# Output products of the last 96 expert blocks in three bf16 passes

**Profiler page.** How to read it: one execution, slowest core, us unless ns; L and a number is a source line. 1 busy time by engine, 2 the same in 40 slices (tenths; PEclk the granted TensorE clock), 3 DMA queues, 4 the chain that set the end, 5 groups by cost and what they waited for, 6 DMA issues and landing times. The chain is left out here.

```text
span 4377.0 us, 50040 instructions
## 1 busy us (share of the span) xinstructions
PE 4093.4 (94%) x17278; PEld 2310.6 (53%) x17278; DVE 2834.8 (65%) x6191; ACT 868.7 (20%) x1479; POOL 638.1 (15%) x548
## 2 busy tenths in 40 slices
PE   7999989899999899999998777998999989999998
PEld 4767655555555555444444555565555545544443
DVE  1676644766679687666645675367778967766663
ACT  3121112122234311000002253211114421100000
POOL 0000000012211132222210000001221222222220
PEclk9999999999999999999999999999999999999999
DMA  4111141199989999999961000116998999999994
GB/s 157 48 47 48 59 155 68 42 346 378 374 304 373 357 384 361 388 398 386 391 260 52 24 1 30 66 49 259 354 340 331 377 349 382 379 394 400 386 391 155
DMA packets 290624, 1099.15 MB, mean 251 GB/s; under 512 B 30576, under 2 KB 130032, under 8 KB 221424
## 3 DMA queue, kind: packets, MB, share of 16 engines
q0 software_dynamic: 74752, 539.00, 31.2%
q1 hardware_dynamic: 140784, 309.99, 20.1%
q10 hardware_dynamic: 74880, 247.50, 14.6%
HBM read 1004.36 MB, written 92.01 MB: 250 GB/s over the span
## 5 line engine op out<-in xcount | busy, mean ns | idle before, releaser
L827 POOL DMA_INDIRECT room_p<-in_uv,ga_eidx_p x512 | 620.4, 1212 | 3068.6 <-DVEq L854 1921.5
L1368 PE MATMUL ex_psF_p<-ex_vst_p,ex_gh_p 128*128 128x512 f32 x1920 | 841.9, 594 | 11.2 <-DVE ex_gh_p L1446 5.5
L933 PE MATMUL sl_psH_p<-eh_spare_p,eh_ust_p 128*128 128x384 f32 x1920 | 638.6, 492 | 23.5 <-PEq L667 23.2
L853 DVE SCALAR_TENSOR_TENSOR ga_acc_p<-room_p,ga_ge_p,ga_acc_p 128x1024 f32<-128x1024 f32 x504 | 625.2, 1282 | 21.5 <-issue 1.3
L839 DVE CUSTOM_DVE_ANT_0 room_p<-room_p,hx_p 128x1024 f32<-128x1024 f32 x512 | 605.9, 1220 | 33.5 <-DMA room_p<-in_uv,ga_eidx_p 18.8
L1368 PEld LDWEIGHTS ex_psF_p<-ex_vst_p,ex_gh_p 128*128 128x128 f32 x1920 | 363.7, 191 | 448.7 <-issue 436.1
L933 PEld LDWEIGHTS sl_psH_p<-eh_spare_p,eh_ust_p 128*128 128x128 f32 x1920 | 364.0, 192 | 275.1 <-issue 37.6
L933 PE MATMUL gt_psH_p<-eh_spare_p,eh_ust_p 128*128 128x384 f32 x1152 | 494.5, 520 | 12.5 <-ACT eh_ge_p L942 9.0
L1368 PE MATMUL ex_psF_p<-eh_ust_p,ex_gh_p 128*128 128x512 f32 x1152 | 499.6, 592 | 0.0
L1368 PEld LDWEIGHTS ex_psF_p<-eh_ust_p,ex_gh_p 128*128 128x128 f32 x1152 | 219.2, 190 | 275.2 <-issue 275.2
L712 PE MATMUL ps_psA_p<-room_p,ps_wst_p 128*128 128x128 f32 (+1 forms) x1024 | 287.1, 440 | 16.3 <-ACTq L150 16.3
(11 more groups left out here) (241 smaller groups left out, 4389.7 us busy)
## 6 DMA issues: line engine op xcount, KB each, us to landing
eh_ust_p<-in_uT SPq DMA_DIRECT2D x256, 512.0 KB, 8.4
ex_vst_p<-in_uv ACTq DMA_DIRECT2D x160, 512.0 KB, 8.1
gates<-gt_gs_p ACTq DMA_DIRECT2D x24, 2048.0 KB, 12.1
ex_gst_p<-gates SPq DMA_DIRECT2D x128, 384.0 KB, 14.9
eh_ust_p<-in_uv ACTq DMA_DIRECT2D x96, 512.0 KB, 8.5
hidden<-eh_ge_p ACTq DMA_DIRECT2D x192, 192.0 KB
ex_est_p<-hidden SPq DMA_DIRECT2D x192, 192.0 KB, 14.0
rec_wst<-in_ada_w SPq DMA_DIRECT2D x48, 512.0 KB, 5.4
```

Source lines behind the costliest of these rows:

```text
L827: self.nc.gpsimd.indirect_dma_start(self.slot[s % self.RING], None, self.uv, bass.IndirectOffsetOnAxis(self.eidx[:, s:s + 1], 0)).then_inc ...
L853: nc.vector.scalar_tensor_tensor(acc[:], row, self.gw[:, s:s + 1], acc[:], op0=ALU.mult, op1=ALU.add)
L933: last = self.nc.tensor.matmul(self.psH[m % 2][:, 0:TD], self.ust[m % self.RAW][:, k, :], self.h_all[:, k, :], start=(k == 0), stop=(k == ...
L1368: last = nc.tensor.matmul(psF[:, t, x, :], gh[n % 3][:, P * t:P * t + P], vbuf[vslot[n]][:, BANK * x:BANK * x + BANK], start=(n == 0), sto ...
```

**Old kernel.**

| what | value |
|---|---|
| time, median of 3 runs | 4380.03 us (4379.7 to 4383.71) |
| profiled execution, its own time | 4378.52 us |
| profiled execution, span | 4377.0 us |
| mean granted TensorE clock, share of full speed | 0.973 |
| TensorE busy | 4093.4 us (94%) |
| VectorE busy | 2834.8 us (65%) |
| ScalarE busy | 868.7 us (20%) |
| GpSimd busy | 638.1 us (15%) |
| DMA over the span | 1099.15 MB, mean 251 GB/s |

**Reference program.**

```python
hb = jax.nn.gelu(jnp.einsum('tkd,td->tk', u[ib], xb), approximate=False)
return jnp.einsum('tk,tkd->td', gb * hb, v[ib])
```

**Patch.** For blocks 32 to 127 (`n >= late`) the output product takes bf16 halves. ScalarE casts v and the gated values to bf16, VectorE subtracts the cast from the original to get the low halves, and TensorE adds three products (high x high, high x low of v, low of the gated values x high of v). The halves of v go to the three pairs of tiles that held those of u, and the halves of the gated values to the tiles `h_hi` and `h_lo`, three slots each. A buffer of v comes free when its low half is made and no longer when its product is. The weight of a first block in the spread of the pairs goes from 2.0 to 2.3.

```diff
--- before.py
+++ after.py
@@ -1287,7 +1287,7 @@
                 sp.wait_ge(sv[s], 16 * (NBL // 2))
 
 
-def peer_experts(nc, cst, modT, uv, gates, hid, gather, eh, late, tag):
+def peer_experts(nc, cst, modT, uv, gates, hid, gather, eh, h_hi, h_lo, late, tag):
 
 
     J, TB = 8, 32
@@ -1310,7 +1310,9 @@
         added = sem("ex_added")
         copied, turned, summed = sem("ex_copied"), sem("ex_turned"), sem("ex_summed")
         last_sum = sem("ex_last_sum")
-        ends = [2.0 * min(n + 1, late) + max(0, n + 1 - late) for n in range(NK)]
+        vh, vl, gh_hi, gh_lo = sem("ex_vh"), sem("ex_vl"), h_hi[:], h_lo[:]
+        cast, rest = sem("ex_cast"), sem("ex_rest")
+        ends = [2.3 * min(n + 1, late) + max(0, n + 1 - late) for n in range(NK)]
         begun = gather.paired
         calls = gather.PAIRS + 1 - begun
         paired = lambda n: min(calls, int(calls * ends[n] / ends[NK - 6]) + 1)
@@ -1361,13 +1363,26 @@
                                 eh.h_hi, eh.h_lo).then_inc(eh.hp, 1)
 
             def output(n):
+                if n >= late:
+                    s = (n - late) % 3
+                    v_hi, v_lo = (h[s].rearrange("p k e -> p (k e)") for h in (eh.u_hi, eh.u_lo))
+                    terms = ((gh_hi, v_hi), (gh_hi, v_lo), (gh_lo, v_hi))
+                    pe.wait_ge(vl, n - late + 1)
+                    pe.wait_ge(rest, n - late + 1)
+                    for t in range(ND):
+                        for i, (g, v) in enumerate(terms):
+                            for x in range(2):
+                                last = nc.tensor.matmul(psF[:, t, x, :], g[:, s, P * t:P * t + P], v[:, BANK * x:BANK * x + BANK],
+                                                        start=False, stop=(n == NK - 1 and i == 2))
+                    last.then_inc(added, 1)
+                    return
                 pe.wait_ge(v_in[vslot[n]], 16 * vturn[n] + 16)
                 pe.wait_ge(gated, n + 1)
                 for t in range(ND):
                     for x in range(2):
                         last = nc.tensor.matmul(psF[:, t, x, :], gh[n % 3][:, P * t:P * t + P],
                                                 vbuf[vslot[n]][:, BANK * x:BANK * x + BANK],
-                                                start=(n == 0), stop=(n == NK - 1))
+                                                start=(n == 0), stop=False)
                 last.then_inc(added, 1)
 
             hidden(0)
@@ -1411,8 +1426,29 @@
                 if vslot[n] >= 3 and vturn[n] == 0:
                     act.wait_ge(eh.ul, late)
                 if vlast[n] is not None:
-                    act.wait_ge(added, vlast[n] + 1)
+                    if vlast[n] < late:
+                        act.wait_ge(added, vlast[n] + 1)
+                    else:
+                        act.wait_ge(vl, vlast[n] - late + 1)
                 act.dma_start(vbuf[vslot[n]], uv[P * n:P * n + P, D:2 * D]).then_inc(v_in[vslot[n]], 16)
+
+            def v_high(n):
+                if n < late or n >= NK:
+                    return
+                act.wait_ge(v_in[vslot[n]], 16 * vturn[n] + 16)
+                act.wait_ge(eh.hp, NK)
+                if n >= late + 3:
+                    act.wait_ge(added, n - 2)
+                nc.scalar.activation(eh.u_hi[(n - late) % 3].rearrange("p k e -> p (k e)"), vbuf[vslot[n]],
+                                     ACT.Copy).then_inc(vh, 1)
+
+            def gated_high(n):
+                if n < late:
+                    return
+                act.wait_ge(gated, n + 1)
+                if n >= late + 3:
+                    act.wait_ge(added, n - 2)
+                nc.scalar.activation(gh_hi[:, (n - late) % 3, :], gh[n % 3][:], ACT.Copy).then_inc(cast, 1)
 
             for n in range(2):
                 v(n)
@@ -1423,6 +1459,8 @@
                 eh.take_high(act, n + 1 + eh.DEPTH)
                 for m in range(vnext[n], vnext[n + 1]):
                     v(m)
+                v_high(n + 1)
+                gated_high(n)
                 gather.gelu(act, begun + paired(n))
             act.wait_ge(added, NK)
             for t in range(ND):
@@ -1441,14 +1479,23 @@
                     e = n - late
                     dve.wait_ge(e_in[e % 5], 16 * (e // 5) + 16)
                     src = est[e % 5]
-                if n >= 3:
+                if 3 <= n < late + 3:
                     dve.wait_ge(added, n - 2)
                 nc.vector.tensor_tensor(gh[n % 3][:].rearrange("p (b t) -> p b t", t=TB),
                                         src[:].rearrange("p (b t) -> p b t", t=TB), gst[n // J % 2][:, :, n % J, :],
                                         ALU.mult).then_inc(gated, 1)
                 eh.take_low(dve, n + 1 + eh.DEPTH)
+                if late <= n + 1 < NK:
+                    dve.wait_ge(vh, n + 2 - late)
+                    s = (n + 1 - late) % 3
+                    nc.vector.tensor_tensor(eh.u_lo[s].rearrange("p k e -> p (k e)"), vbuf[vslot[n + 1]],
+                                            eh.u_hi[s].rearrange("p k e -> p (k e)"), ALU.subtract).then_inc(vl, 1)
                 while gather.paired < begun + paired(n):
                     gather.pair(dve)
+                if n >= late:
+                    dve.wait_ge(cast, n - late + 1)
+                    s = (n - late) % 3
+                    nc.vector.tensor_tensor(gh_lo[:, s, :], gh[n % 3][:], gh_hi[:, s, :], ALU.subtract).then_inc(rest, 1)
             dve.drain().then_inc(last_sum, 1)
             for o, t in enumerate(outs):
                 dve.wait_ge(turned, o + 1)
@@ -1480,7 +1527,7 @@
             peer_scores(nc, cst, modT, wqk, h_hi, h_lo, hx, room, vals, idxs, eh, tag)
             peer_select(nc, cst, vals, idxs, pk, gather, eh, tiles, pairs, tag, ada)
         peer_gates(nc, cst, pk, gates, gather, eh, tiles, tag)
-        peer_experts(nc, cst, modT, uv, gates, hid, gather, eh, late, tag)
+        peer_experts(nc, cst, modT, uv, gates, hid, gather, eh, h_hi, h_lo, late, tag)
 
 
 NQ, NKV = AH * HD // P, AKV * HD // P
```

**Predicted.** Waits coupling TensorE, ScalarE and VectorE were to bound the late blocks: 44 pairs x 12.4 + 30 = 576 us against 491, 85 us longer per layer, 170 in all. Predicted 4560 us, range 4460 to 4690.

**Effect.** Run time went up by 7.7%.

The changed kernel takes 4715.96 us (median of 4 runs, 4710.76 to 4719.65) against 4379.86 us before: a ratio of 1.0767, 95% interval 1.0748 to 1.0785. It is slower by 336 us, outside the stated range of 4460 to 4690 us.

A forecast was written before the change was run, and what follows sets the result against it.

The forecast's parts named there:

- the ring: Late blocks: products, cast, subtraction, pair, low half and handovers wait on one another, about 12.4 us for two blocks.
- the lower clock: TensorE in late blocks: gaps of some 4.5 us may lower its clock, which sets the range's upper end.
- The saving on TensorE: Late blocks: 18 bf16 products at about 3.9 us free 1.2 us per block, about 230 us in all.
- VectorE has no room: Late blocks: two blocks with a pair need 9.8 us of VectorE against 10.2 us before.
- the term for the products: TensorE in late blocks: 18 bf16 products counted at 3.9 us in the 12.4 us for two blocks.
- The rival on the fast side: Late blocks: VectorE runs ahead, 98 per cent used, and DMA sets the end at about 4330 us; faster 0.10.

**Why the prediction was right in its mechanism and wrong in its size.**

**The main cause.** In the late blocks the change closed a ring: the products of a block start only when VectorE has made the low gated half, which stands behind a gathered pair; the cast of v for the block three on, made two blocks later, waits for those products, because the halves have three slots; the subtraction that makes v's low half waits for the cast; and the next pair stands behind that subtraction. With the low half put ahead of the pair, and not one instruction less, the kernel took 4373.55 us instead of 4715.96; with the old order and a fourth slot it took 4378.41 us. Either opens the ring, and either takes away all of the 336 us.

**The clock is the second part of it.** The ring leaves TensorE idle for about 4.5 us per pair, after which its clock falls from 2.4 to 1.2 GHz for a time, and the products that follow are in the ring. With products that nothing reads put into that gap, and the ring left as it was, the granted clock was 1.00 instead of 0.86 and the kernel took 4563.05 us. So of the 336 us about 153 (4716 - 4563) are the lower clock and about 183 (4563 - 4380) the ring at full clock.

**The saving on TensorE was priced rightly and didn't count.** The prediction had 18 bf16 products at about 3.9 us against 5.11 for the float32 product; at full clock, where blocks follow without a gap, a block of 18 starts every 3.88 us (4309.11 to 4312.99 us in the changed kernel), and from the first start to the last end 18 take 4.06. It also said that the saving, some 230 us over both layers, would not be seen because VectorE has no room. With the ring open there is next to no gain: the time is 0.9981 of the time before with the low half ahead of the pair, and 0.9995 with four slots. In the first of these VectorE is 90% busy with a round of 10.2 us for two blocks, as long as TensorE took for two blocks before, and the chain of waits in that round runs through VectorE and one cast on ScalarE alone. The DMA engines are at a share of 0.99 there, but no engine waits for a DMA in those blocks (3900 to 4300 us); whether they would end the gain of a shorter round isn't shown.

**The ring was seen beforehand, and its length at full clock was right.** The prediction added cast, subtraction, pair, low half, handovers and products to 12.4 us for two blocks and 576 us for the late blocks of a layer. With TensorE's gap filled by products that nothing reads they measured 12.43 and 578 us, and that kernel 4563 us where 4560 was predicted.

**The step that failed is the term for the products.** It stood in the sum at 3.9 us, the price at full clock, and the lower clock was left to the upper end of the range ("Gaps of some 4.5 us may also lower TensorE's clock"). In the changed kernel the products in the ring took 5.86 us on average over 41 rounds of the second layer, where at full clock they take 4.06 from the first start to the last end. That is 1.80 us more in each round, and 1.80 x 44 pairs x 2 layers = 158 us, an estimate; the run with the gap filled gives the whole as 153 us. The range allowed 130 us above the likeliest time, so this one term put the result 26 us outside it. The trace of before had rows that price such a gap. Near its end eight records of the same kind took 1.04 us right behind other work and 1.97 us behind a gap of 5.29 us, and the granted clock was 0.50 from 4364 to 4370 us:

```profile
4354.04 1.04 PE L1391 MATMUL ex_psH_p<-ident,ga_acc_p 128*128 128x128 f32 x8
...
4363.53 1.97 PE L1391 MATMUL ex_psH_p<-ident,ga_acc_p 128*128 128x128 f32 x8 [5.29 <-DVE XT L1459]
```

A gap that comes back every round should have been priced at the lower clock in the likeliest case.

The Trainium skill, TensorE: Matmul & The Clock Gate, section "HAM oscillation — how this bites in real kernels", describes a kernel whose every step waits for data, falls back to the lower clock in the wait and starts cold each time. This case's trace agrees: between 4100 and 4600 us the mean clock was 0.86, with a stretch of 0.50 behind each of the 35 gaps.

**The rival on the fast side did not come.** The prediction gave 0.10 to VectorE running ahead, with DMA setting the end at about 4330 us. That needs the ring open, and with it open, by the low half put ahead of the pair, the time was 4374 us: the round of VectorE with the cast, 10.2 us, was the limit.

**What to carry to other kernels.**

When an engine takes over new work for each block, follow one block round through all engines and count the slots: a result that another engine waits for should stand ahead of long work that nobody waits for, and one slot more can do the same. A ring shows in the waits as engines that wait for one another equally often, with none of them full. If the ring leaves TensorE a gap in every round, price the matmuls behind that gap at the clock that a row shows after such a gap.

**What was not expected of the hardware.**

Adding 24 products per gap that nothing reads made the kernel faster by 153 us, because TensorE's clock was then 1.00 instead of 0.86.

In the kernel with the low gated half ahead of the pair, TensorE's waits did not lower the clock in one layer and did in the other:

```profile
2000.00:2200.00 200.00, 169.70 (x686) 71.21 (x699) 180.67 (x255) 63.27 (x97) 48.71 (x40) 0.91 0.99 384
4000.00:4200.00 200.00, 155.04 (x696) 67.78 (x709) 179.16 (x252) 63.70 (x98) 47.23 (x38) 1.00 0.99 380
```

In the second layer (4000 to 4200 us) it waited 2.3 us per pair (44.2 us in 19 waits) and the clock stayed at 1.00. In the first layer of the same execution (2000 to 2200 us) it waited 1.5 us (29.3 us in 20 waits), the products being longer, and the clock was 0.91. Why the layers differ isn't known. VectorE was 90% busy in both stretches, and the late products lasted 481 us in both layers, so a lower clock outside the chain that sets the pace cost no visible time.
